# A transformer block on eight cores: front pieces as gapless blocks, another order of steps around the state, another place for the level differences

**Profiler page.** How to read it: one execution, slowest core, us unless ns; L and a number is a source line. 1 busy time by engine, 2 the same in 40 slices (tenths; PEclk the granted TensorE clock), 3 DMA queues, 4 the chain that set the end, 5 groups by cost and what they waited for, 6 DMA issues and landing times.

```text
span 256.2 us, 3617 instructions; the slowest of 8 cores (252.3 to 256.2 us)
## 1 busy us (share of the span) xinstructions
PE 232.6 (91%) x1451; PEld 145.5 (57%) x1451; DVE 110.8 (43%) x214; ACT 88.9 (35%) x168; POOL 60.8 (24%) x50
## 2 busy tenths in 40 slices
PE   0099999999999989989999999899999999999872
PEld 0078959666464646754798655575533333656541
DVE  0489502275899999999343112923210000000012
ACT  2587126904925830494405303641010110000001
POOL 0005149815360590240344740000000000000000
PEclk9999999999999999999999999999999999999997
DMA  7999999999998999986899999999999999999971
GB/s 97 315 331 317 346 313 352 327 312 359 335 343 293 320 299 306 313 256 249 261 306 313 333 348 329 356 336 352 344 349 336 354 339 319 320 331 353 330 304 41
DMA packets 12996, 79.65 MB, mean 311 GB/s; under 512 B 1842, under 2 KB 2162, under 8 KB 4404
## 3 DMA queue, kind: packets, MB, share of 16 engines
q1 hardware_dynamic: 12980, 79.43, 93.0%
HBM read 79.16 MB, written 0.26 MB: 310 GB/s over the span
## 4 chain that ended last, share of the span: by engine, by line
issue 41%; PE 33%; DMA 8%; DVE 6%; ACT 6%; POOL 3%; SPq 0%; POOLq 0%; ACTq 0%
PE bank L649 8%; PE bank L650 7%; PE bank L651 7%; PE bank L668 6%; DMA slot<-in_stream 5%; DMA xr<-in_x 4%; DVE bo L1410 2%; POOL b L598 2%; DVE b L1411 2%; PE bank L921 1%; PE bank L698 1%; ACT w_hi L1073 1%; ACT b L1172 1%; POOL w_lo L560 1%; ACT v L1059 1%
## 5 line engine op out<-in xcount | busy, mean ns | idle before, releaser
L560 POOL TENSOR_TENSOR w_lo<-slot,w_hi 128x1024 fp32r<-128x1024 f32 (+1 forms) x17 | 40.8, 2410 | 65.3 <-ACT w_hi L1073 65.1
L668 PE MATMUL bank<-slot,xq 128*64 128x512 f32 (+1 forms) x160 | 33.3, 557 | 0.0
L564 POOL TENSOR_TENSOR stat<-stat 128x2 f32<-128x2 f32 (+3 forms) x5 | 4.8, 958 | 106.0 <-DVE stat L1569 102.1
L1073 ACT ACTIVATE w_hi<-slot 128x1024 fp32r<-128x1024 f32 (+1 forms) x18 | 18.4, 1045 | 31.1 <-DMA slot<-in_stream 24.1
L668 PE MATMUL bank<-slot,hT 128*64 128x512 f32 x128 | 28.5, 595 | 0.0
L649 PE MATMUL bank<-x_hi,w_hi 128*128 128x512 f32 x32 | 14.1, 440 | 12.2 <-DVE x_lo L1306 12.2
L1562 DVE SCALAR_TENSOR_TENSOR h<-bank,stat,h 128x256 f32<-128x256 f32 x2 | 1.0, 484 | 54.3 <-PE bank L1033 54.3
L649 PE MATMUL bank<-w_hi,x_hi 128*128 128x512 f32 (+2 forms) x64 | 23.0, 360 | 0.0
L650 PE MATMUL bank<-w_lo,x_hi 128*128 128x512 f32 (+2 forms) x64 | 22.5, 351 | 0.0
L651 PE MATMUL bank<-w_hi,x_lo 128*128 128x512 f32 (+2 forms) x64 | 22.4, 351 | 0.0
L1041 PE MATMUL bank<-slot,uT 128*64 128x256 f32 x192 | 21.2, 380 | 0.0
(11 more groups left out here) (271 smaller groups left out, 390.7 us busy)
## 6 DMA issues: line engine op xcount, KB each, us to landing
slot<-in_stream SPq DMA_DIRECT2D x66, 1024.0 KB, 16.7
slot<-in_stream SPq DMA_DIRECT2D x4, 512.0 KB, 19.9
xr<-in_x SPq DMA_DIRECT2D x4, 512.0 KB, 9.8
slot<-in_stream SPq DMA_DIRECT2D x2, 640.0 KB, 23.4
memr<-in_mem SPq DMA_DIRECT2D x1, 1024.0 KB, 25.7
slot<-in_stream SPq DMA_DIRECT2D x2, 488.0 KB, 11.6
slot<-in_stream SPq DMA_DIRECT2D x1, 976.0 KB, 20.2
uk<-in_uk SPq DMA_DIRECT2D x1, 256.0 KB, 10.2
```

Of the source, the lines that this page charges most:

```text
L560: pool.tensor_tensor(lo, whole, hi.bitcast(f32), ALU.subtract).then_inc(split_done, 1)
L564: return pool.tensor_tensor(rs, ms, minus_half[:, 0:rs.shape[-1]], ALU.pow)
L668: last = pe.matmul(bank_of(key)[side * Q:(side + 1) * Q, at:at + width], lhs(n * ks + kk), w[:, ws:ws + width], start=kx == 0, stop=kx == ...
L1073: act.activation(hi, whole, ACT.Copy).then_inc(hi_made, 1)
```

**Timings so far.**

- median of 3 runs: 259.26 us (258.37, 259.26, 276.51)
- the profiled execution: 257.97 us, span of its slowest core 256.2 us
- spans of cores 0 to 7: 252.3, 256.2, 253.3, 255.9, 255.9, 253.2, 256.1, 253.0 us
- busy share of the span, core 1: TensorE 91%, VectorE 43%, ScalarE 35%, GpSimd 24%
- DMA: 79.65 MB a core, mean 311 GB/s
- one residual half on GpSimd (L560): mean 2.41 us
- four value copies on ScalarE (L1059): 2.42 us

**Reference program.**

```python
xn = rmsnorm(h, attn_norm_w)
proj = xn @ w_in                      # hq hf hv hg | cq ckv kr kidx widx | mq | gate_logits
o_a = hgrn2_mix(hq, hf, hv, lb)       # recurrent state, 4 heads, chunks of 64
o_a = rmsnorm(o_a, w) * silu(hg)
o_b = dsa_mix(...)                    # index scores, top 128 keys, sparse attention in a latent space
o_c = mem_cross(mq, mem, ...)         # attention to 256 memory rows: k_m, v_m = rmsnorm(mem) @ w_mem_kv
merged = sum(sigmoid(gate_logits)[i] * (o_i @ w_br_i))
h = h + merged @ w_out
h = h + square(relu(rmsnorm(h) @ w_mlp_up)) @ w_mlp_down
return rmsnorm(h, final_norm_w)
```

**Modification.**

- The front comes in eight pieces: w 0 to 1, x 0, x 1, w 2 to 3 (256 KB each), then x 2 to 3, w 4 to 7, x 4 to 5, x 6 to 7 (512 KB each).
- Every piece or half unit lies in HBM as one gapless block (128 rows, one behind another), x too; units narrower than 2048 are packed.
- Order: `hqg 2` ahead of `kdT`; `qT`, `gate 1,0` and `gate 1,1` ahead of `hv 1,1`; `gate 1,2` and `gate 1,3` behind it; `S` and `mq` behind these; `br 0` between `vm 1,0` and `vm 1,1`.
- `lev` lies at `XS_AT`. `XS_AT` is a place for the stream only after `lev 1`, not from `kdT` on; `KV_AT` is one from `hv 1,1` until `lev 0`.
- ScalarE: `qT`'s copy ahead of the value copies, `split(12)` and `split(13)` behind them; `split(14)` ahead of `gate_tanh(1)`; half unit 18 gets w_hi buffer 4.
- VectorE's level differences wait for `kdT 3` and not for `hv 3`.

```diff
-            [("mrs",), ("hv", 0, 0), ("gate", 0, 3), ("hqg", 0), ("hv", 0, 1), ("hqg", 1)] +
+            [("mrs",), ("hv", 0, 0), ("gate", 0, 3), ("hqg", 0), ("hv", 0, 1), ("hqg", 1), ("hqg", 2)] +
             [("kdT", t) for t in range(TT)] +
-            [("hqg", 2), ("hv", 1, 0), ("hqg", 3), ("hv", 1, 1), ("qT",), ("gate", 1, 0), ("S",), ("gate", 1, 1),
-             ("gate", 1, 2), ("mq",), ("gate", 1, 3)] +
+            [("hqg", 3), ("hv", 1, 0), ("qT",), ("gate", 1, 0), ("gate", 1, 1), ("hv", 1, 1), ("gate", 1, 2), ("gate", 1, 3),
+             ("S",), ("mq",)] +
...
-             ("vm", 0, 0), ("vm", 0, 1), ("oaT",), ("br", 0), ("vm", 1, 0), ("vm", 1, 1),
+             ("vm", 0, 0), ("vm", 0, 1), ("oaT",), ("vm", 1, 0), ("br", 0), ("vm", 1, 1),
...
-FRONT = (("w", 0, 4), ("x", 0, 2), ("x", 2, 4), ("w", 4, 8), ("x", 4, 6), ("x", 6, 8))
-HI_OF = (0, 1, 2, 3, 0, 1, 2, 3, 0, 1, 2, 0, 1, 4, 0, 1, 0, 1, 0, 1)
+FRONT = (("w", 0, 2), ("x", 0, 1), ("x", 1, 2), ("w", 2, 4), ("x", 2, 4), ("w", 4, 8), ("x", 4, 6), ("x", 6, 8))
+HI_OF = (0, 1, 2, 3, 0, 1, 2, 3, 0, 1, 2, 0, 1, 4, 0, 1, 0, 1, 4, 0)
...
+def in_halves(n, units):
+    return units[n][0] == ("sm", 0, 0) or n == len(units) - 1
+
+
+def in_blocks(a, parts):
+    return np.concatenate([a[:, c0:c1].ravel() for c0, c1 in parts])
...
-    lev = place("lev", [P, NL, H * Q], KV_AT)
+    lev = place("lev", [P, NL, H * Q], XS_AT)
...
-             (("full", ("kdT", TT - 1)), XS_AT, ("kdT", TT - 1), ("lg", 0)),
+             (("full", ("lev", 1)), XS_AT, ("lev", 1), ("lg", 0)),
+             (("full", ("hv", TT - 1)), KV_AT, ("hv", 1, 1), ("lev", 0)),
...
+            def block_of(n, c0, c1):
+
+                return slots[slot_of[n]][:, c0:c1], stream[n][c0 * P:c1 * P].rearrange("(p c) -> p c", p=P)
+
...
-                    sp.dma_start(xr[:, k0:k1, :],
-                                 x[:, k0 * T:k1 * T].rearrange("p (k t) -> p k t", t=T)).then_inc(front_in[c], 16)
+                    sp.dma_start(xr[:, k0:k1, :], x[k0 * P * T:k1 * P * T].rearrange("(p k t) -> p k t", p=P, t=T)).then_inc(
+                        front_in[c], 16)
...
+                if HI_OF[n] == 4 and UNITS[at][0][0] == "km":
+                    act.wait_ge(relu_used, JH)
                 elif HI_OF[n] == 4:
-                    act.wait_ge(relu_used, JH)
+                    act.wait_ge(A_ready, H // 2)
...
-            split(12)
             full(act, ("hqg",))
...
-            split(13)
+            copy(qT[:], ("qT",), bank_of(("qT",))[:, 0:H * Q])
             for t in range(TT):
                 copy(v[:, t, :], ("hv", t), scale=x_rs[:, t:t + 1])
-            copy(qT[:], ("qT",), bank_of(("qT",))[:, 0:H * Q])
+            split(12)
+            split(13)
...
+            split(14)
             gate_tanh(1)
-            split(14)
...
-            full(dve, ("hv", TT - 1))
+            full(dve, ("kdT", TT - 1))
```

More of the change, by code:

```diff
@@ L489, in _ @@
         def _(sp):
+            def block_of(n, c0, c1):
+                return slots[slot_of[n]][:, c0:c1], stream[n][c0 * P:c1 * P].rearrange("(p c) -> p c", p=P)
             def load(n):
-                s = slot_of[n]
                 if before[n]:
                     used(sp, before[n])
-                step, _, _ = UNITS[n]
-                width = WIDTH_OF.get(step[0], UNIT)
-                at = width // 2 if step == ("sm", 0, 0) or n == len(UNITS) - 1 else 0
+                width = WIDTH_OF.get(UNITS[n][0][0], UNIT)
+                at = width // 2 if in_halves(n, UNITS) else 0
                 if n == len(UNITS) - 1:
-                    sp.dma_start(slots[s][:, 0:at], stream[n][:, 0:at]).then_inc(last_half_in, 16)
-                sp.dma_start(slots[s][:, at:width], stream[n][:, at:width]).then_inc(slot_in[s], 16)
+                    sp.dma_start(*block_of(n, 0, at)).then_inc(last_half_in, 16)
+                sp.dma_start(*block_of(n, at, width)).then_inc(slot_in[slot_of[n]], 16)
             sp.dma_start(col[:], cols).then_inc(first_in, 16)
@@ L503, in _ @@
                 if kind == "x":
-                    sp.dma_start(xr[:, k0:k1, :],
-                                 x[:, k0 * T:k1 * T].rearrange("p (k t) -> p k t", t=T)).then_inc(front_in[c], 16)
-                else:
-                    cs = slice(k0 * 2 * P, k1 * 2 * P)
-                    sp.dma_start(slots[slot_of[0]][:, cs], stream[0][:, cs]).then_inc(front_in[c], 16)
+                    sp.dma_start(xr[:, k0:k1, :], x[k0 * P * T:k1 * P * T].rearrange("(p k t) -> p k t", p=P, t=T)).then_inc(
+                        front_in[c], 16)
+                else:
+                    sp.dma_start(*block_of(0, k0 * 2 * P, k1 * 2 * P)).then_inc(front_in[c], 16)
             for n in range(1, len(UNITS)):
@@ L511, in _ @@
                 if step == ("sm", 0, 0):
-                    sp.dma_start(slots[slot_of[n]][:, 0:2 * SM], stream[n][:, 0:2 * SM]).then_inc(first_half_in, 16)
+                    sp.dma_start(*block_of(n, 0, 2 * SM)).then_inc(first_half_in, 16)
                 if step == ("sm", 1, 0):
@@ L1666, in weight_units @@
     units = [w for step in PE_ORDER if step in made for w in made[step]]
-    stream = np.zeros((len(units), P, UNIT), np.float32)
+    stream = np.zeros((len(units), P * UNIT), np.float32)
+    table, _ = unit_table()
     for n, w in enumerate(units):
-        stream[n, :, :w.shape[1]] = w
+        width = w.shape[1]
+        parts = [(0, width // 2), (width // 2, width)] if in_halves(n, table) else [(0, width)]
+        if n == 0:
+            parts = [(k0 * 2 * P, k1 * 2 * P) for kind, k0, k1 in FRONT if kind == "w"]
+        stream[n, :w.size] = in_blocks(w, parts)
     return stream
@@ L1695, in lay_out @@
         turned = x.T.reshape(KT, P, T).transpose(1, 0, 2).reshape(P, KT * T)
+        turned = in_blocks(turned, [(k0 * T, k1 * T) for kind, k0, k1 in FRONT if kind == "x"])
         packed = np.concatenate([own[:, 0:N], own[:, N:D]], axis=0)
```

**After the run.** Change in run time: -1.7%.

The changed kernel takes 253.98 us (median of 8 runs, 253.17 to 267.86), the kernel before in the same comparison 258.98 us: ratio 0.983, 95% interval 0.979 to 0.987. On the chip of the last four experiments it is 257.27 against 262.24 us, ratio 0.983 again (0.979 to 0.987). The forecast was 254.0 in a range of 249.5 to 257.5. The change makes the kernel faster; whether by 2% stays open, as the interval holds 0.98. In some executions the cores of one die or both run at a lower granted clock; the ratios leave these out (the first comparison then has medians of 253.9 and 258.5 us, 4.6 apart), and where nearly all were so, in the first four experiments and in `e8_lev_old_place`, there is no ratio and only cores at full clock are read. A ratio can differ a little from that of the two medians.

What follows compares the result with a forecast made beforehand. The weight stream, ending last, was taken as the bound: -4.3 + 0.4 - 0.5 = -4.4 us took the profiled 257.97 to 253.6, and 0.4 added for undisturbed runs gave 254.0 us; range 249.5 to 257.5.

Steps and rivals of the forecast that it cites:

- The bound: Whole kernel: the weight stream ends last, so TensorE's further gains become waiting in `down`.
- The order: TensorE: Middle of the kernel: reordering removes waits of 0.9 us at `kdT` and 1.2 before `S`, chain 2.1 us shorter.
- The order: slots: Loads issue earlier, filling stream holes in 84 to 124 us: 4.3 us gained, 0.4 given back.
- The cost of VectorE, ScalarE and GpSimd: Middle of the kernel: moved splits, copies and residuals stay covered; cost 0, bound 2 us, within TensorE's slack.
- Cost 0: Claim that the shifted work of VectorE, ScalarE and GpSimd in the middle adds no time; bound 2 us.
- The cover of 2.2 us at `km 0`: VectorE's `mn_lo` ends at 120.0 us, TensorE reaches `km 0` at 122.2: 2.2 us to spare.
- The one of 0.9 us at `lev`: VectorE's last product ends by 127.2 us, `lev` comes behind 128.1: 0.9 us to spare.
- The front: Kernel start: 0.5 MB needed instead of 1, first matmul at 9.6 us, 2.6 earlier; stream gains 0.5 us.
- Gaps matter: Rival, chance 0.25: gapped pieces hold the pair at 423 GB/s in 3 to 9 us; 2.3 us more gain, 251.7.
- The sum: Whole kernel: stream terms -4.3 + 0.4 - 0.5 = -4.4 us, TensorE waits 2.8 us in `down`; 254.0 us.
- A full queue is not a fast queue: Rival, chance 0.17: refilled stretches run only at the 622 GB/s of 124 to 140 us; 256.9 us.
- Short rows: Rival, chance 0.08: front paced by rows, not bytes, two more pieces cost 5.2 us; 259.2 us, slower.

Runs made afterwards that it cites:

- the last four experiments: Four kernels on one chip: changed kernel; it with old front; kernel before with new front; changed kernel with eight gapped pieces. 257.27, 260.08, 258.95, 260.05 us.
- the first four experiments: Changed kernel with six gapped, six gapless or eight gapped front pieces, and kernel before with eight gapless pieces; no ratio, three run again on another chip.
- e8_lev_old_place: Changed kernel with the level differences back at their old place, waiting for the last value half; no ratio, spans 253.5 to 255.0 us on cores 2 to 7.
- e5: Changed kernel without the third product of `vm`, 3.7 us less matmul work; 256.90 us, ratio 0.979 to the kernel before.
- e6: Changed kernel loading only half of two units of `up 2`, 1 MB less per core; 254.62 us, ratio 0.969 to the kernel before.
- f1: Changed kernel with the old layout and six gapped front pieces, so order, places and copies alone; 260.08 us, ratio 0.992 to the kernel before.
- f2: Kernel before with only the gapless layout and the eight front pieces; 258.95 us, ratio 0.990 to the kernel before.
- e7: Changed kernel with SyncE again waiting for the memory residuals `mn_lo` before `br 2`; 260.19 us, ratio 0.993 to the kernel before.
- f0: Changed kernel, nothing altered, as a reference on another chip; 257.27 us, ratio 0.983 to the kernel before.
- f4: Changed kernel with eight front pieces but the old gapped layout; 260.05 us, ratio 0.993 to the kernel before.

**Why the prediction came out right, and where it did not.**

*The bound.* Right: the stream ends last. `e5` (less work for TensorE: 0.4 us) and `e6` (less stream: 2.65 us) show it directly.

*The order: TensorE.* Right: the waits at `kdT` and `S` are gone, as is their 2.1 us.

*The order: slots.* The times of the loads are right. 96.3, 106, 113.5 and 115.4 us less the 4.4 us of the earlier start are 91.9, 101.6, 109.1 and 111.0; `vm 0` and `vm 1` went out at 91.3 and 100.9, the group with `br 2` between 106.7 and 110.6. What it was worth is the term that was mis-sized. The prediction took 4.3 - 0.4 = 3.9 us. In bytes this is exactly what came (5.6 - 1.7 us between 84 and 140 us). But at the end the order alone brings 2.2 us (`f1`), and with the layout already there 1.7 (258.95 - 257.27). The rest is lost as the queue runs dry at the end. Windows of core 7 after, and the weight load of TensorE that takes up the last unit:

```profile
238.00:240.00 2.00, 0.62 (x8) 0.40 (x8) 0.00 (x0) 0.00 (x0) 0.00 (x0) 1.00 0.88 293
240.00:242.00 2.00, 1.41 (x14) 0.67 (x10) 0.43 (x1) 0.00 (x0) 0.00 (x0) 1.00 0.27 100
242.00:244.00 2.00, 1.34 (x12) 0.92 (x14) 0.47 (x2) 0.51 (x2) 0.00 (x0) 1.00 0.06 25
```

```profile
245.14 0.74 PEld L1043 LDWEIGHTS bank<-slot,uT 128*64 128x64 f32 x8
```

The share falls to 0.27 and 0.06 while TensorE still waits: at 0.06 one DMA engine of 16 is at work, and the last units land with it. In the kernel before, core 1, it is still full at 246 us, and its last unit lands at 249.2:

```profile
244.00:246.00 2.00, 1.76 (x16) 1.06 (x16) 0.00 (x0) 0.00 (x0) 0.00 (x0) 1.00 0.99 414
```

```profile
249.24 0.70 PEld L1033 LDWEIGHTS bank<-slot,uT 128*64 128x64 f32 x8 [0.16 <-DMA slot<-in_stream]
```

So the last landing came 4.1 us earlier (245.1 against 249.2), while the lead in bytes was 5.1 us at 190. The traces let this be summed up: the idle time of the 16 DMA engines between 230 us and the core's last load, divided by 16 and averaged over the cores. With holes in the stream it is 1.3 us (the kernel before), 2.3 (`f2`) and 1.6 (`e7`), without them 2.5 (the changed kernel), 4.0 (`f0`), 4.6 (`f1`), 3.0 (`f4`), 3.8 (`e5`) and 2.7 (`e6`). Against `f2`, the changed kernel leads by 1.15 MB at 190 us, which is 3.4 us, and loses 1.7 of it at the end: 1.7 are left, as measured. `e7`, with nothing but one hole put back, has the short end again. So the loss goes with the lack of holes, though each figure is of one execution and the two groups come close (2.3 and 2.5). Whether the reason is that the engines drift apart when none waits for the others stays open.

*The cost of VectorE, ScalarE and GpSimd.* "Cost 0" holds for the end, but the step was wrong in itself: the covers were worked out with VectorE's durations from the old rows. GpSimd's residuals moved from beside the differences to beside `bias` and from nowhere to beside `qd` and `silu`. The cover of 2.2 us at `km 0` shrank to 0.3. The one of 0.9 us at `lev` held, and was larger than said: VectorE's last level product ends at 120.8 us, `lev` starts at 123.4. But the masking behind it had no term at all, and there `o` waits 0.9 us. The stream's slack hid it, as the prediction's bound had it.

*The front.* This step failed. "The stream gets no byte less ... I take 0.5" looked at the first pieces alone and took 348 GB/s in 12 to 16 us as proof that gaps cost nothing. `f4` shows 2.8 us for the layout, which is the forecast's 0.5 and the 2.3 of the rival "Gaps matter" together. Its place was another one, though: against the kernel before, no lead is left at 16 us, and 0.58 MB are there at 56. They come in the stretch of the packed narrow units (`sm`, `proj`), which the change named ("units narrower than 2048 are packed") and which no step priced. The windows of the earlier trace rows leave out 16 to 84 us, where it could have been seen. The first matmul came at 7.8, not at 9.6 us; the 1.8 us more went into `down` as waiting (4.7 in place of 2.8 us).

*The sum.* -4.4 was forecast and -4.6 to -5.0 measured, but as 2.2 from the order and 2.8 from the layout (counted the other way round, 3.3 from the layout and 1.7 from the order), not as 3.9 and 0.5. One term too large and one too small met in the middle, and that was luck; the total is no proof of the parts.

*The rivals.* "A full queue is not a fast queue" is partly true: at a share of 0.98 to 0.99 the pair moves 645, not 679. "Short rows" is half true, and only with gaps: the eight gapped pieces lie 0.42 MB behind the six at 16 us (3.25 against 3.67), which is made up by the end (260.05 and 260.08 us), so the 4 us estimated for two more transfers do not appear; packed, no loss is seen at the front, where the changed kernel is 0.09 MB ahead of `f1` at 16 us. The Trainium skill ("DMA: Bandwidth & Descriptors", Latency and other measured facts) advises contiguous tiles where the row pitch is a large power of two. Its direction holds here at pitches of 8 and 16 KB, far below those it names, though with a loss of a sixth in the window above (264 against 319 GB/s), not a half, and only where the rows leave gaps.

**What to carry to other kernels.**

Where a stream ends last, count the bytes moved by each point of time in both kernels: it tells where a lead arises and where it is lost, also in stretches that nobody suspected. Lay every load out as one gapless block, the narrow ones too, and look for waits on the issuing queue whose signal comes from a busy compute engine: one of them cost 2.9 us with TensorE busy beside it. And a cover is only as good as the durations of both engines side by side: check who else is active before taking a duration from a row.

**What the hardware showed.**

- VectorE beside GpSimd: each residual of GpSimd (128x1024 float32, two inputs in SBUF, 2.4 us) costs VectorE about 2.1 us. `bias` took 2.60 in place of 0.42 us and 2.73 in place of 0.69, `qd` 2.63 in place of 0.42, `silu` 2.58 in place of 0.42, the six differences 6.82 in place of 2.72 beside two residuals. It is no slowing in proportion: an instruction started 0.3 us behind the residual (108.68 against 108.42) ends when the residual does, plus its own 0.4 us. The other way round, VectorE's product of 118.99 us, begun 0.18 us ahead of GpSimd, takes its usual 1.76 us, and GpSimd's pair 6.34 in place of 4.9. The Trainium skill ("SBUF — State Buffer", Who interferes with whom) has it as an exclusive lock on the shared port pair, in which the later of the two fully blocks; these rows agree.
- DMA from HBM: rows of 5 KB, 8 KB apart, are in a stretch (36 to 44 us) in which a core moved 264 GB/s with the engines 0.94 busy; with the same rows packed it moved 319, with as many packets in the whole kernel.
- The 16 DMA engines of a core do not end together: in the changed kernel the share begins to fall 5 us before the last landing, to 0.27 and 0.06. Behind a stream with holes the end is shorter (idle engine time of 1.3 to 2.3 us against 2.5 to 4.6).
